# Attention layers: last column group computed as keys, then values; map stages without a gap; rope of the dilated heads on VectorE

## The diff under test

The late column group is computed as two halves of 256 columns, each over all eight row chunks: keys in stages 8 to 11 into banks 0 and 1, values in stages 12 to 15 into banks 2 and 3, with an evacuation of its own for each half (stages 11 and 15). The stage without a new map is gone (25 stages become 24), and with it the special order of stage 17. VectorE ropes columns 0 to 511 in stages 9 and 10, and the late keys in stage 14 instead of 16; GpSimd's rope of them is taken out. Output chunks take the token halves in the order 0, 1. The weight halves of one tile are prepared one or more stages later.

```diff
-STAGES, LATE = MAPS + 5, 16
+STAGES, TURN_C = MAPS + 4, 15
...
-            return s if 0 <= s < LATE else s - 1 if LATE < s <= MAPS else None
+            return s if 0 <= s < MAPS else None
...
# TensorE
+                def late_chunk(i):
+
+                    for kc in (2 * (i % 4), 2 * (i % 4) + 1):
+                        c, first = LATE_TILE + kc // 4, kc % 4 * 512 + 256 * (i // 4)
+                        slot = tile_ready(sec, c)
+                        for t in range(NT):
+                            ins = wide_part(sec, c, t, kc, 256, slice(first, first + 256), 2 * (i // 4) + t, 0, kc == 0, kc == KC - 1)
+                        if i >= 4 and kc % 4 == 3:
+                            ins.then_inc(used[slot], 1)
+                        elif i == 3 and kc == KC - 1:
+                            ins.then_inc(late_k.sem, 1)
...
-                    t, cc = 1 - i // 2, i % 2
+                    t, cc = i // 2, i % 2
                     if k == 0 and cc == 0:
-                        n = 4 if t == 1 else 5
+                        n = 5 + t
...
-                        wide_chunk(LATE_TILE + (s - 8) // 4, (s - 8) // 4, 0, s % 4)
+                        if s == 12:
+                            pe.wait_ge(evac_a.sem, evac_a.at(sec, 4))
+                            pe.wait_ge(evac_v.sem, evac_v.at(sec, 4))
+                        late_chunk(s - 8)
...
-                    if turn and s != LATE + 1:
+                    if turn:
                         turn_block(m)
-                    if s == LATE - 1:
+                    if s == TURN_C:
                         turn_c()
...
-                    if turn and s == LATE + 1:
-                        turn_block(map_at(s))
                     filler(s)
...
# ScalarE
+                    if s == 8:
+                        evac(sec, 3)
+                    if s == 11:
+                        act.wait_ge(late_k.sem, late_k.at(sec, 1))
+                        act.activation(pr[:, 0, 512:VA], ps[:, 0, 0:256], ACT.Copy, scale=rstd[:, 0:1]).then_inc(evac_a.sem, 1)
+                    if s == 15:
+                        act.wait_ge(used[sec.slot(LATE_TILE + 1)], sec.fill(LATE_TILE + 1) + 1)
+                        act.activation(pr[:, 0, VA:1024], ps[:, 2, 0:256], ACT.Copy, scale=rstd[:, 0:1]).then_inc(evac_a.sem, 1)
                     if s <= 3:
                         prepare_half(sec, 7 + s // 2, s % 2)
-                    elif s % 4 in (1, 2):
+                    elif s in (14, 15):
+                        prepare_half(sec, 11, s - 14)
+                    elif s % 4 in (1, 2) and s not in (13,):
                         prepare_half(sec, 8 + s // 4, s % 4 - 1)
-                    if s == 8:
-                        evac(sec, 3)
-                    if s == LATE - 1:
-                        evac(sec, 4)
...
# GpSimd
-                pool.wait_ge(rope_b.sem, rope_b.at(sec, 1))
-                pool.wait_ge(evac_a.sem, evac_a.at(sec, 4))
-                pool.wait_ge(evac_v.sem, evac_v.at(sec, 4))
-                for t in range(NT):
-                    ins = rotate(pool, step, pr[:, t, 0:512].rearrange("p (h d) -> p h d", d=AD), 512 // AD, AD // 2,
-                                 rope[:, t, 0:32], rope[:, t, 32:64], rope_pa, rope_pb)
...
# VectorE
                     if s == 8:
                         evac(3)
-                    if s == LATE - 1:
-                        evac(4)
-                    if s == LATE:
+                    if s == 11:
+                        vec.wait_ge(late_k.sem, late_k.at(sec, 1))
+                        ts(pr[:, 1, 512:VA], ps[:, 1, 0:256], rstd[:, 1:2], None, ALU.mult).then_inc(evac_v.sem, 1)
+                    if s == 15:
+                        vec.wait_ge(used[sec.slot(LATE_TILE + 1)], sec.fill(LATE_TILE + 1) + 1)
+                        ts(pr[:, 1, VA:1024], ps[:, 3, 0:256], rstd[:, 1:2], None, ALU.mult).then_inc(evac_v.sem, 1)
+                    if s in (9, 10):
+                        t = s - 9
+                        vec.wait_ge(evac_a.sem, evac_a.at(sec, 4))
+                        vec.wait_ge(evac_v.sem, evac_v.at(sec, 4))
+                        ins = rotate(vec, step, pr[:, t, 0:512].rearrange("p (h d) -> p h d", d=AD), 512 // AD, AD // 2,
+                                     c64[t], s64[t], rope_va, rope_vb)
...
+                    if s == 14:
                         vec.wait_ge(evac_a.sem, evac_a.at(sec, 5))
                         vec.wait_ge(evac_v.sem, evac_v.at(sec, 5))
...
-                    elif s % 4 in (3, 0):
+                    elif s in (16, 17):
+                        prepare_half(sec, 11, s - 16)
+                    elif s % 4 in (3, 0) and s != 15:
                         prepare_half(sec, 8 + (s - 2) // 4, (s + 1) % 4)
+                prepare_half(sec, 13, 1)
                 prepare(sec, 14)
```

More of the change, by code:

```diff
@@ L268, in build @@
         uT_ready = Stage(sem("uT_ready"), times(2, MLP + " cf sc"))
-        evac_a = Stage(sem("evac_a"), {"attn": 5, "ret": 12})
-        evac_v = Stage(sem("evac_v"), {"attn": 5, "ret": 8})
+        evac_a = Stage(sem("evac_a"), {"attn": 6, "ret": 12})
+        evac_v = Stage(sem("evac_v"), {"attn": 6, "ret": 8})
         feed_T = Stage(sem("feed_T"), {"attn": 1, "ret": 8, "cf": 4})
@@ L292, in build @@
         rope_done = Stage(sem("rope_done"), {"ret": 4})
+        late_k = Stage(sem("late_k"), {"attn": 1})
         rope_c = Stage(sem("rope_c"), {"attn": 1})
@@ L1300, in attn @@
                     m = map_at(s)
-                    turn = m is not None and first_of_block(m)
-                    if turn and s != LATE + 1:
+                    if m is not None and first_of_block(m):
                         block_out(m)
-                    if s == LATE - 1:
+                    if s == TURN_C:
                         act.wait_ge(feed_T.sem, feed_T.at(sec, 1))
@@ L1329, in attn @@
                         act.activation(pair_out(i)[0], ps[:, 7, 0:S], ACT.Copy).then_inc(feed_hi.sem, 1)
-                    if turn and s == LATE + 1:
-                        block_out(map_at(s))
+                    if s == 8:
[6 more added lines that the diff above has]
+                        act.activation(pr[:, 0, VA:1024], ps[:, 2, 0:256], ACT.Copy, scale=rstd[:, 0:1]).then_inc(evac_a.sem, 1)
                     if s <= 3:
                         prepare_half(sec, 7 + s // 2, s % 2)
-                    elif s % 4 in (1, 2):
+                    elif s in (14, 15):
+                        prepare_half(sec, 11, s - 14)
+                    elif s % 4 in (1, 2) and s not in (13,):
                         prepare_half(sec, 8 + s // 4, s % 4 - 1)
-                    if s == 8:
-                        evac(sec, 3)
-                    if s == LATE - 1:
-                        evac(sec, 4)
                 prepare(sec, 14)
@@ L1919, in attn @@
                         ins.then_inc(sub_done.sem, 1)
-                    if s <= 5:
-                        prepare_half(sec, 6 + s // 2, s % 2)
-                    elif s % 4 in (3, 0):
-                        prepare_half(sec, 8 + (s - 2) // 4, (s + 1) % 4)
                     if s == 8:
                         evac(3)
-                    if s == LATE - 1:
-                        evac(4)
-                    if s == LATE:
+                    if s == 11:
[10 more added lines that the diff above has]
+                                     c64[t], s64[t], rope_va, rope_vb)
+                        if t == 0:
+                            step.link(ins)
+                        else:
+                            ins.then_inc(rope_a.sem, 1)
+                            vec.wait_ge(rope_a.sem, rope_a.at(sec, 1))
+                    if s == 14:
                         vec.wait_ge(evac_a.sem, evac_a.at(sec, 5))
@@ L1937, in attn @@
                                 ins.then_inc(rope_a_late.sem, 1)
+                    if s <= 5:
+                        prepare_half(sec, 6 + s // 2, s % 2)
+                    elif s in (16, 17):
+                        prepare_half(sec, 11, s - 16)
+                    elif s % 4 in (3, 0) and s != 15:
+                        prepare_half(sec, 8 + (s - 2) // 4, (s + 1) % 4)
+                prepare_half(sec, 13, 1)
                 prepare(sec, 14)
```

## The computation

```python
h = rmsnorm(x, ln1_g[layer])
proj = h @ w_in[layer]
qa, ka, va, cq, ckv, kr, qc, kc, vc = jnp.split(proj, split_idx, axis=-1)
out_a = mixer_dilated(qa, ka, va, cos64, sin64)   # 6 heads of 64, rope on qa and ka
out_b = mixer_mla(cq, ckv, kr, ...)               # 6 heads
out_c = mixer_diff(qc, kc, vc, ...)               # 4 heads of 2 maps
x = x + jnp.concatenate([out_a, out_b, out_c], axis=-1) @ w_o[layer]
u = rmsnorm(x, ln2_g[layer]) @ w_up[layer]
x = x + jnp.square(jax.nn.relu(u)) @ w_down[layer]
```

## Baseline

| what | before |
|---|---|
| median of 3 runs | 2042.0 us (2041.72 to 2042.04) |
| the profiled execution's own time | 2040.44 us |
| its span in the trace | 2038.6 us |
| TensorE matmuls busy | 1951.6 us, 96% |
| VectorE busy | 1285.6 us, 63% |
| ScalarE busy | 970.9 us, 48% |
| GpSimd busy | 86.1 us, 4% |
| mean granted TensorE clock | 0.987 |
| score matmuls of the maps, first to last of both layers | 65.7 to 449.4 us |

### Profiler output for the unedited kernel

The page is one execution under the profiler, slowest core; times in us unless marked ns, Lnnn a source line. Parts: engine busy times, 40 slices in busy tenths (PEclk is TensorE's granted clock), DMA queues, the critical chain, the costliest instruction groups (busy, mean ns, idle before and its releaser), DMA issues.

```text
span 2038.6 us, 25900 instructions
## 1 busy us (share of the span) xinstructions
PE 1951.6 (96%) x10584; PEld 1639.3 (80%) x10584; DVE 1285.6 (63%) x1649; ACT 970.9 (48%) x1251; POOL 86.1 (4%) x124
## 2 busy tenths in 40 slices
PE   6999999989999999999999899999999999999998
PEld 5768888768887876888887688889888887778887
DVE  5866666876656665576665475666665667456664
ACT  5645444555444444454455454444544454345443
POOL 0300000210000000001000000000000000000000
PEclk9999999999999999999999899999999999999999
DMA  7335653525554754366643356545566556345651
GB/s 245 124 104 167 192 195 125 186 63 193 190 187 144 237 182 143 125 197 197 195 135 109 109 179 197 192 131 189 165 218 188 195 193 198 140 132 182 191 187 62
DMA packets 197150, 340.59 MB, mean 167 GB/s; under 512 B 6758, under 2 KB 128234, under 8 KB 197033
## 3 DMA queue, kind: packets, MB, share of 16 engines
q1 hardware_dynamic: 193024, 331.04, 49.9%
q10 hardware_dynamic: 4008, 7.90, 1.1%
HBM read 337.88 MB, written 1.05 MB: 166 GB/s over the span
## 4 chain that ended last, share of the span: by engine, by line
PE 85%; DVE 7%; ACT 5%; issue 2%; DMA 0%; POOL 0%; ACTq 0%; DVEq 0%
PE ps L550 19%; PE ps L552 18%; PE ps L551 18%; PE ps L658 13%; PE ps L656 8%; PE ps L655 2%; ACT w_hi L1122 2%; PE ps L1039 1%; ACT xT L1174 1%; DVE w_lo L1618 1%; ACT arena L1168 1%; PE ps L565 1%; DVE arena L1875 1%; PE ps L1006 1%; PE ps L809 1%
## 5 line engine op out<-in xcount | busy, mean ns | idle before, releaser
L1618 DVE TENSOR_TENSOR w_lo<-w_raw,w_hi 128x2048 fp32r<-128x2048 f32 x300 | 691.5, 2311 | 266.2 <-ACT w_hi L1122 265.8
L1122 ACT ACTIVATE w_hi<-w_raw 128x2048 fp32r<-128x2048 f32 x302 | 574.0, 1912 | 117.0 <-PE ps L552 108.7
L658 PE MATMUL ps<-xT,w_hi 128*128 128x512 f32 x1176 | 419.1, 396 | 0.0
L550 PE MATMUL ps<-w_hi,u_h 128*128 128x512 f32 (+1 forms) x1032 | 408.9, 396 | 9.2 <-DVE u_l L2020 3.5
L552 PE MATMUL ps<-w_hi,u_l 128*128 128x512 f32 (+1 forms) x1032 | 403.1, 391 | 0.0
L551 PE MATMUL ps<-w_lo,u_h 128*128 128x512 f32 (+1 forms) x1032 | 402.9, 390 | 0.0
L656 PE MATMUL ps<-xT,w_lo 128*128 128x256 f32 x1344 | 347.3, 279 | 0.0
L550 PE MATMUL ps<-w_hi,xT 128*128 128x512 f32 (+2 forms) x800 | 292.5, 366 | 8.9 <-DVE w_lo L1618 5.1
L552 PE MATMUL ps<-w_hi,xT 128*128 128x512 f32 (+2 forms) x800 | 285.2, 357 | 0.0
L551 PE MATMUL ps<-w_lo,xT 128*128 128x512 f32 (+2 forms) x800 | 285.1, 356 | 0.0
L656 PEld LDWEIGHTS ps<-xT,w_lo 128*128 128x128 f32 x1344 | 253.3, 189 | 13.6
(11 more groups left out here) (222 smaller groups left out, 1832.7 us busy)
## 6 DMA issues: line engine op xcount, KB each, us to landing
w_raw<-mlp_w_dram SPq DMA_DIRECT2D x128, 1024.0 KB, 5.6
w_raw<-ret_w_in_dram SPq DMA_DIRECT2D x48, 1024.0 KB, 5.1
w_raw<-w_up_dram SPq DMA_DIRECT2D x32, 1024.0 KB, 5.7
w_raw<-w_down_dram SPq DMA_DIRECT2D x32, 1024.0 KB, 4.9
w_raw<-w_in_dram SPq DMA_DIRECT2D x16, 1024.0 KB, 5.3
w_raw<-ret_w_out_dram SPq DMA_DIRECT2D x16, 1024.0 KB, 4.8
w_raw<-cf_w_pw_dram SPq DMA_DIRECT2D x12, 1024.0 KB, 5.3
w_raw<-sc_w_in_dram SPq DMA_DIRECT2D x12, 1024.0 KB, 5.1
```

Of the source, the lines that this page charges most:

```text
L550: pe.matmul(dst, lh, rh, start=start, stop=False)
L658: ins = pe.matmul(ps[:, bank, :], w_hi[:, slot, wsl], both, start=False, stop=kc == KC - 1)
L1122: act.activation(w_hi[:, slot, :], w_raw[:, slot, :], ACT.Copy).then_inc(hi_ready[slot], 1)
L1618: tt(w_lo[:, slot, :], w_raw[:, slot, :], w_hi[:, slot, :].bitcast(F32), ALU.subtract).then_inc(lo_ready[slot], 1)
```

## Timing with the edit

New time over old: 0.9936, so faster.

The changed kernel takes 2029.18 us (median of 6 runs, 2028.43 to 2031.61) against 2042.02 us for the kernel before in the same comparison: a ratio of 0.9936, 95% interval 0.9926 to 0.9946. It is faster by 12.8 us.

What follows compares the result with a forecast made beforehand. TensorE was taken as busy through almost all the attention map stages except around the empty stage. Gain 5.8 us less about 1.3 us is 4.5 us a layer, 9 us for two: 2033 us, 8 in 10 between 2028.5 and 2038.

Steps and rivals of the forecast that it cites:

- a stop of TensorE: Around the empty stage: waits of 1.3 and 2.9 us plus 1.6 us at the lower clock, 5.8 us a layer removed.
- the rope that VectorE takes over: Stages 9 and 10: two ropes add 4.4 us a layer to VectorE; 1.4 us remains after about 3 us come back.
- the evacuation waits: TensorE's two in-order waits for the late columns' evacuations, perhaps 0.5 us each.
- the empty stage: Stage without a new map in each attention layer: said to cost 5.8 us a layer, which the change removes.
- faster normalisations give back: VectorE's normalisations, slow at 2.68 and 2.21 us beside GpSimd's rope: about 3 us of VectorE time come back.
- the two engines hinder each other: GpSimd's rope and VectorE's normalisations: read as slowing each other, 2.68 and 2.21 us where the later one takes 0.55.
- The way to the other side: VectorE already the releaser in stages 9 to 15: 4.4 us rope and 1 to 2 us waits exposed, 2043 us; no separate chance.

## Looking back

### Why the prediction was right on the gain, and which term it mis-sized

The forecast was 2033 us, between 2028.5 and 2038; measured were 2029.2 us. It had two terms a layer: 5.8 us gained by taking away a stop of TensorE, and 1.3 us lost to the rope that VectorE takes over and to the evacuation waits. The first was somewhat less, 5.15 us in the second layer and 4.8 us in the first; the second had the wrong sign, a gain of 1.3 us. The two misses go opposite ways, and in sum the layers became 6.5 and 6.1 us shorter, not 4.5 us: the time fell near the lower end of the range.

**The main cause: the late rope no longer stands in front of the second block of dilated heads.** Before, VectorE evacuated the whole late group and subtracted two weight halves in stages 15 and 16 before it reached the rope of the 256 late key columns. TensorE stood still for it twice in each layer: 1.3 us for a normalisation that came behind the first of these halves and the evacuation, then 2.9 us for the rope. VectorE's order before, in the second layer (evacuation, second weight half, first and last operation of the late rope):

```profile
430.21 0.74 DVE L1794 TENSOR_SCALAR arena<-ps,st 128x512 f32<-128x512 f32 x1
...
432.07 1.22 DVE L1628 TENSOR_TENSOR w_lo<-w_raw,w_hi 128x1024 fp32r<-128x1024 f32 x1
433.21 0.42 DVE L1513 TENSOR_TENSOR arena<-arena,rope 128x256 f32<-128x256 f32 x1
...
435.54 0.28 DVE L1516 TENSOR_TENSOR arena<-arena 128x128 f32<-128x128 f32 x1
```

TensorE's clock was then at its lower level for some 4 us (granted clock 0.50 from 436 to 440 us). Computing the keys first lets this rope run in stage 14, and both waits are gone: from the transpose of the `out_c` heads to the layer's end the second layer went from 43.69 to 38.54 us, 5.15 us less, against the 5.8 us that were forecast. That the rope's place is what counts was shown directly. With the empty stage put back alone the kernel took 2026.2 us and its clock stayed up; with the late rope moved back into that stage as well, behind a weight half, it took 2038.7 us, 12.5 us more, and TensorE waited 4.1 us for it in each layer. The forecast put this cost under the heading of the empty stage. That heading was wrong: with the stage put back the layers were 0.3 us shorter, not longer, and the rope moved into it cost 6.3 us in the second layer and 5.3 us in the first. The wait of 1.3 us for the normalisation is also gone in the kernel with the stage put back; whether the smaller evacuation or the later weight halves took it away was not tested alone.

**The mis-sized term: the rope of 512 columns on VectorE.** The forecast left 1.4 us of this rope over after what faster normalisations give back, added two evacuation waits of 0.5 us, and charged 1.3 us a layer. Its terms add up to 2.4 us, which would have put the kernel at about 2035 us; it did not say which part it took as hidden. Measured, the stretch from stage 8 to the transpose of the `out_c` heads became shorter by 1.3 us (24.74 to 23.42 us), and TensorE had no wait there for an evacuation of the late columns. The sum went wrong because it counted VectorE's busy time, not the place of the work. The slow normalisations stood ahead of the maxima, for which TensorE's next scores wait: before, TensorE waited 2.2 us in two stages for the maxima behind them, and after the change not at all there:

```profile
406.21 0.46 PE L808 MATMUL ps<-arena 96*128 96x128 f32 x2 [1.23 <-DVE st L1875]
...
410.22 0.46 PE L808 MATMUL ps<-arena 96*128 96x128 f32 x2 [0.96 <-DVE st L1875]
```

The rope stands behind the maxima, in time in which VectorE would have waited for ScalarE's exponentials and for the late keys (0.85, 1.31 and 1.12 us with the rope left out). With this rope left out altogether the layer was only 0.54 us shorter, so some 3.6 of the 4.2 us that it measures are hidden. With GpSimd doing it in the changed kernel the layer was 1.8 us longer and the kernel took 2032.5 us.

**That the two engines hinder each other held.** In the forecast it was a reading of two slow rows. With the rope put back on GpSimd the pairs of normalisations took 2.27 and 1.59 us again instead of 0.75 and 0.55 us; in every kernel without it they were fast. So GpSimd hardly relieved VectorE: over the whole execution VectorE was busy 1284.6 us with this rope on GpSimd and 1278.2 us with the rope left out, 6.4 us for a rope that it does itself in 7.5 us (1285.7 us). The Trainium skill, in "GPSIMD Engine Reference", section "Key points", says that GpSimd shares its SBUF interfaces with VectorE and contends with VectorE instructions in a 2-port mode or with two SBUF inputs. The trace agrees as far as it goes: normalisations that read only SBUF were slow beside GpSimd, while the maxima, which read PSUM and one SBUF tensor, took 0.28 us beside it as elsewhere. Not everything that reads only SBUF was slow: a reciprocal of 128 x 2 elements took 0.16 us beside GpSimd, and a weight half with two SBUF inputs its usual 1.22 us, while GpSimd's operation that began during that half took 1.66 us, against 1.27 us for the same operation on the other 128 tokens.

**The way to the other side** was that all of the rope would be exposed and the gain eaten, at 2043 us. It did not come, since the normalisations' slowness had the cause that was assumed, and since most of the rope lies in VectorE's idle time.

**The two parts do not add.** With the rope on VectorE as the only change the kernel took 2043.5 us, no faster than before (ratio 1.0007, 0.9998 to 1.0017), though the stretch from stage 8 to the transpose of the `out_c` heads was 1.7 us shorter: TensorE reached the same stop (1.3 and 2.9 us) earlier in the layer and then ran longer at the lower clock, and the rest of the layer was 2.2 us longer (2.9 us in the first layer). Only once the stop was gone was the rope's move worth 3.3 us of the 12.8 by the medians, 3.6 us by the trace.

Not settled: whether the empty stage put back makes the kernel about 0.3 us a layer faster, as both layers of its one trace show; and why its median is 3 us lower, when in the traces most of the difference lies behind the attention layers, in code that is the same (1569.5 us against 1574.9 us).

### What to carry to other kernels

When one engine stops for another in a pipeline of stages, look for the small piece of work that stands behind larger ones in the releasing engine's order, and move that piece ahead: here two ropes of 1.3 us each in a layer decided 12.5 us over two layers. Price work that is moved to a busy engine by what stands behind it in that engine's order up to the next release, not by its length. And a gain ahead of a stop that stays is not kept: test such parts together with the removal of the stop.

### What the runs showed of the hardware that was not expected

- The lower clock after a stop of 4.2 us lasted differently for the same instructions. In the second layer of the kernel before, the granted clock was 0.50 from 436 to 440 us and 0.99 from 440 to 446 us; with VectorE roping as the only change the stop was as long, and from 440 to 446 us the clock was still 0.65. The first layer shows the same (0.99 and 0.57 in the 6 us that follow). From the transpose of the `out_c` heads to its end the layer took 2.2 and 2.9 us longer for it; why the clock stayed low longer is open.
- Matmuls of 256 columns follow each other at 0.12 us and those of 512 at 0.23 us, each with its own weight load. Splitting the late group in two halves of 256 columns cost TensorE next to nothing: 12 matmuls a stage in place of 6, and, with the rope on VectorE in both, the stretch from stage 8 to the transpose of the `out_c` heads took 23.42 us split and 23.04 us unsplit, evacuation waits included (the later weight halves also differ between these two).
- Beside GpSimd's rope a VectorE operation on 128 x 2 elements took 1.05 us, against 0.23 us undisturbed, and it ended at 397.5 us, as GpSimd's operation did. In the other direction, a GpSimd operation of 1.27 us took 1.66 us when it began while VectorE was in a weight half. This looks like waiting for the other's whole instruction rather than sharing in turns; no run isolates it.
